# A transformer step with 32 experts: earlier requests at the start, a first norm in halves, and a last expert added by a 0/1 matmul

### What is the reference?

```python
sh1, sc1, ga1, sh2, sc2, ga2 = split(silu(c) @ w_ada + b_ada, 6)      # c: 1 + 8 rows
h = rms_norm(x, g_norm1) * (1 + sc1) + sh1
q_sb, k_sb, v_sb, q_mb, k_mb, v_mb, g_sb, g_mb = split(h @ w_in)      # k, v are outputs too
x = x + ga1 * merge(attend(...))            # stick-breaking and MoBA, sample rows over cached pages
h2 = rms_norm(x, g_norm2) * (1 + sc2) + sh2
top_logit, top_e = top_k(h2 @ w_router + b_router, 4)
gate = softmax(top_logit)
ffn[token] = sum over its 4 experts e of gate * (swiglu(h2 @ w_gu[e] + b_gu[e]) @ w_down[e] + b_down[e])
y = x + ga2 * ffn                           # y_prompt, y_sample
```

### What was edited?

Start: SyncE no longer waits for the constants and c before the first w_ada load; the small loads are ordered anew (bias and gains get a semaphore of their own); TensorE multiplies the first two w_ada chunks before it transposes x; the first norm, the high part (ScalarE) and the low part (VectorE) of its rows are made in two halves, and the first projection waits for the first half only, then at its middle for the second. Modulation chunk 2 is transposed into bank 3, and the fifth projection waits for modulation 2 of 3, the sixth for the third. Attention: the prompt steps of the first two groups come later beside the value matmuls, and ScalarE does the exponentials of the sample rows before the prompt copies. Experts: eleven small chores (x1 transposed back, ga2 laid out by rows, weighted biases, all summed into `base`) run after experts with few rows instead of after the last. End: the last expert's rows are not scattered (zeros are written to their places before); they go to `y_last`, 128 x 1024 with zeros elsewhere, and TensorE adds them by a 0/1 matrix `token_hot`; the table is read back as soon as the last expert's chunks have been used; VectorE adds rows in pairs, and TensorE adds the two sums by an identity matmul into the same PSUM banks.

```diff
+CHORES = [("gates", 0, 0)] + [("gain", kind, hf) for kind in range(2) for hf in range(2)]
+CHORES += [("base", i, hf) for i in range(NT) for hf in range(2)]
+_quiet = [it for it in range(4, NE - 1) if WAYS[it] > 1 and WAYS[it + 1] > 1]
+assert len(_quiet) >= len(CHORES) and WAYS[NE - 1] == 4
+CHORE_AFTER = dict(zip(_quiet, CHORES))
...
-            sp.wait_ge(in_const, 16)
-            sp.wait_ge(in_c, 16 * 5)
...
-            for i in (2, 0, 1):
-                a, n = TILES[i]
-                dst = ring[0:n, 2 * i:2 * i + 2, :].rearrange("p s c -> p (s c)") if i < 2 else last_rows[0:n, :]
-                sp.dma_start(dst, Y4[TOPK * a:TOPK * (a + n), :].rearrange("(p k) n -> p (k n)", k=TOPK)
-                             ).then_inc(back[i], 16)
-            sp.wait_ge(y_ready, 1)
-            sp.dma_start(o["y_prompt"][0, 0:P, :], acc[:, 0, :]).then_inc(y_out, 16)
-            sp.wait_ge(y_small, 1)
-            sp.dma_start(o["y_sample"].rearrange("b t n -> (b t) n"), acc[0:NSM, 2, :]).then_inc(y_out, 16)
-            sp.wait_ge(y_ready, 2)
-            sp.dma_start(o["y_prompt"][0, P:NPR, :], acc[:, 1, :]).then_inc(y_out, 16)
+            for i, (a, n) in enumerate(TILES):
+                sp.wait_ge(chunks_used, (NE - 1) * EXP_CHUNKS + 2 * i + 2)
+                sp.dma_start(wide[0:n, 2 * i:2 * i + 2, :].rearrange("p s c -> p (s c)"),
+                             Y4[TOPK * a:TOPK * (a + n), :].rearrange("(p k) n -> p (k n)", k=TOPK)).then_inc(back[i], 16)
+            for i, (a, n) in enumerate(TILES):
+                sp.wait_ge(y_ready, i + 1)
+                dst = o["y_prompt"][0, a:a + n, :] if i < 2 else o["y_sample"].rearrange("b t n -> (b t) n")
+                sp.dma_start(dst, base[0:n, i, :]).then_inc(y_out, 16)
...
+                if it + 1 == NE - 1:
+                    pool.indirect_dma_start(
+                        Y4.rearrange("t (h n) -> (t h) n", h=4),
+                        bass.IndirectOffsetOnAxis(ap=rows_of[:, (NE - 1) % 3, 0:1], axis=0), zeros, None,
+                        bounds_check=NTOK * TOPK * 4 - 1, oob_is_err=False).then_inc(zeroed, 16)
+                if 0 <= it < NE - 1:
...
-            act.wait_ge(h_ready, 1)
-            act.activation(hP[0], hT[:, :, :], ACT.Copy).then_inc(hp_high, 1)
+            for n in range(2):
+                act.wait_ge(h_ready, n + 1)
+                act.activation(hP[0][:, 4 * n:4 * n + 4, :], hT[:, 4 * n:4 * n + 4, :], ACT.Copy).then_inc(hp_high, 1)
...
-                for j in pair:
-                    copies_of(j)
                 if gi == 0:
                     softplus(Z, T1, dl_ready)
                 exponentials(gi + 1)
+                for j in pair:
+                    copies_of(j)
                 copy_product(gi)
...
+                if isinstance(it, int) and it == NE - 1:
+                    act.wait_ge(last_zeroed, 1)
+                    for g in range(4):
+                        rows = slice(CAP // 4 * g, CAP // 4 * (g + 1))
+                        last = act.activation(y_last[rows, 256 * g:256 * g + 256], PS[rows, 4, 0:256], ACT.Copy,
+                                              scale=gate_of[rows, at:at + 1])
+                    last.then_inc(y_scaled, 1)
...
-                chain(TT(hT[:, :, :], xT[:, :, :], rst.unsqueeze(1).to_broadcast([P, DT, NTOK]), ALU.mult))
-                sh = modT[:, 3 * k * DT:(3 * k + 1) * DT, :]
-                for m in range(DT):
-                    last = TS(hT[:, m, 0:NPR], hT[:, m, 0:NPR], gs[:, k, m, 0:1], sh[:, m, 0:1], ALU.mult, ALU.add)
-                hs = hT[:, :, NPR:NTOK].rearrange("p m (b t) -> p m b t", t=NNEW)
-                shape = [P, DT, NSEQ, NNEW]
-                chain(TT(hs, hs, gs[:, k, :, 1:9].unsqueeze(3).to_broadcast(shape), ALU.mult))
-                TT(hs, hs, sh[:, :, 1:9].unsqueeze(3).to_broadcast(shape), ALU.add).then_inc(h_ready, 1)
+                for half in ((slice(0, 4), slice(4, DT)) if k == 0 else (slice(0, DT),)):
+                    n = half.stop - half.start
+                    chain(TT(hT[:, half, :], xT[:, half, :], rst.unsqueeze(1).to_broadcast([P, n, NTOK]), ALU.mult))
+                    if half.start:
+                        low_part_of_rows(slice(0, 4))
+                    sh = modT[:, 3 * k * DT:(3 * k + 1) * DT, :]
+                    for m in range(half.start, half.stop):
+                        last = TS(hT[:, m, 0:NPR], hT[:, m, 0:NPR], gs[:, k, m, 0:1], sh[:, m, 0:1], ALU.mult, ALU.add)
+                    hs = hT[:, half, NPR:NTOK].rearrange("p m (b t) -> p m b t", t=NNEW)
+                    shape = [P, n, NSEQ, NNEW]
+                    chain(TT(hs, hs, gs[:, k, half, 1:9].unsqueeze(3).to_broadcast(shape), ALU.mult))
+                    TT(hs, hs, sh[:, half, 1:9].unsqueeze(3).to_broadcast(shape), ALU.add).then_inc(h_ready, 1)
+
+            def low_part_of_rows(half):
+                dve.wait_ge(hp_high, 1 + half.start // 4)
+                TT(hP[1][:, half, :], hT[:, half, :], hP[0][:, half, :].bitcast(F32), ALU.subtract).then_inc(hp_low, 1)
 
             norm(0)
-            dve.wait_ge(hp_high, 1)
-            TT(hP[1], hT[:, :, :], hP[0].bitcast(F32), ALU.subtract).then_inc(hp_low, 1)
+            low_part_of_rows(slice(4, DT))
...
+            def dve_chore(kind, i, hf):
+                if kind != "base":
+                    return
+                n, m = CHORES.index((kind, i, hf)), TILES[i][1]
+                part = base[0:m, i, 512 * hf:512 * hf + 512]
+                dve.wait_ge(chore_fill, n + 1)
+                dve.wait_ge(chore_done, n)
+                dve.wait_ge(h2_out, 32)
+                chain(TT(part, PS[0:m, 7, :], ga2n[0:m, i // 2, 512 * hf:512 * hf + 512], ALU.mult))
+                chain(TT(part, PS[0:m, 5, :], part, ALU.add))
+                dve.sem_inc(chore_done, 1)
...
+                if it + 1 == NE - 1:
+                    dve.wait_ge(info_ready, NE)
+                    for i, (a, m) in enumerate(TILES):
+                        last = TS(token_hot[:, i, :], iota, token_at[:, i:i + 1], None, ALU.is_equal)
+                    last.then_inc(hot_ready, 1)
...
+            def rows_back(i, m):
+                return wide[0:m, 2 * i:2 * i + 2, :].rearrange("p s (k n) -> p (s k) n", n=D)
+
             for i, (a, m) in enumerate(TILES):
-                biased = h2n[0:m, i, :]
-                dve.wait_ge(bd_fill, i + 1)
-                chain(TT(c3(biased, 512), PS[0:m, BIAS_BANKS[i]:BIAS_BANKS[i] + 2, :], c3(ga2n[0:m, i // 2, :], 512), ALU.mult))
-                chain(TT(acc[0:m, i, :], acc[0:m, i, :], biased, ALU.add))
-            dve.sem_inc(acc_ready, 1)
-            for i in range(2):
                 dve.wait_ge(back[i], 16)
-                rows = ring[:, 2 * i:2 * i + 2, :].rearrange("p s (k n) -> p (s k) n", n=D)
-                chain(TT(rows[:, 0:2, :], rows[:, 0:2, :], rows[:, 2:4, :], ALU.add))
-                chain(TT(rows[:, 0, :], rows[:, 0, :], rows[:, 1, :], ALU.add))
-                chain(TT(rows[:, 0, :], rows[:, 0, :], ga2n[:, 0, :], ALU.mult))
-                chain(TT(acc[:, i, :], acc[:, i, :], rows[:, 0, :], ALU.add))
-                dve.sem_inc(y_ready, 1)
+                rows = rows_back(i, m)
+                TT(rows[:, 0:2, :], rows[:, 0:2, :], rows[:, 2:4, :], ALU.add).then_inc(pairs_ready, 1)
+            for i, (a, m) in enumerate(TILES):
+                dve.wait_ge(tail_fill, i + 1)
+                scaled = rows_back(i, m)[:, 2, :]
+                chain(TT(c3(scaled, 512), PS[0:m, TAIL_BANKS[i]:TAIL_BANKS[i] + 2, :], c3(ga2n[0:m, i // 2, :], 512), ALU.mult))
+                TT(base[0:m, i, :], base[0:m, i, :], scaled, ALU.add).then_inc(y_ready, 1)
...
-            pe.wait_ge(set_copy, 8)
-            for k in range(DT):
+            pe.wait_ge(set_copy, 1)
+            for k in range(2):
+                modulation(0, k)
+            pe.wait_ge(in_x, 32)
+            for n in range(6):
+                turn_tokens(n)
+            for k in range(2, DT):
...
+                    if q == 2:
+                        pe.wait_ge(hp_low, 2)
...
                 if at == 4:
+                    pe.wait_ge(mod_ready, 2)
+                if at == 5:
                     pe.wait_ge(mod_ready, 3)
...
-            BESIDE = [{1: (turn_prompt, 2 * gi), 2: (prompt_values, 2 * gi),
-                       4: (turn_prompt, 2 * gi + 1), 5: (prompt_values, 2 * gi + 1)} for gi in range(2)]
-            BESIDE += [{hh: ((turn_prompt, prompt_values)[hh % 2], 4 + hh // 2) for hh in range(8)}]
+            BESIDE = [{5: [(turn_prompt, 2 * gi)], 6: [(prompt_values, 2 * gi), (turn_prompt, 2 * gi + 1)],
+                       7: [(prompt_values, 2 * gi + 1)]} for gi in range(2)]
+            BESIDE += [{hh: [((turn_prompt, prompt_values)[hh % 2], 4 + hh // 2)] for hh in range(8)}]
...
+            def pe_chore(kind, i, hf):
+                m = (P, NSM)[i] if kind == "gain" else TILES[i][1]
+                if chores[0]:
```

(107 more changed lines are left out.)

59 lines of the change are left out of this document (17 added, 42 removed).

### What did one profiled run look like?

One profiled execution on the slowest core, in us unless ns is written; L12 is line 12 of the kernel. 1 busy time (PEld: TensorE's weight loads), 2 busy tenths in 40 slices (PEclk: granted clock), 3 DMA queues, 4 the chain that ended last, 5 costly groups with the idle time before them and its releaser, 6 DMA issues.

```text
span 1687.6 us, 21658 instructions
## 1 busy us (share of the span) xinstructions
PE 1378.4 (82%) x8263; PEld 724.2 (43%) x8263; DVE 407.9 (24%) x775; ACT 287.8 (17%) x498; POOL 305.5 (18%) x289
## 2 busy tenths in 40 slices
PE   5697976787899768998989899898988989877763
PEld 2356753343589634343433434343343434322221
DVE  2256244534112442111111102111111111100006
ACT  1222443334143110100000101100010010000001
POOL 1345522231157110100101010100101010000003
PEclk9898997898899779999999999999999999986665
DMA  9663776696554738999999999999999999999963
GB/s 338 247 250 137 272 257 228 222 337 212 200 176 149 277 110 279 409 410 409 409 409 409 397 409 399 410 405 384 409 398 409 360 409 409 388 409 407 406 273 140
DMA packets 159403, 547.06 MB, mean 324 GB/s; under 512 B 14575, under 2 KB 14695, under 8 KB 155906
## 3 DMA queue, kind: packets, MB, share of 16 engines
q1 hardware_dynamic: 141856, 496.93, 76.7%
q0 software_dynamic: 16544, 45.72, 7.5%
q10 hardware_dynamic: 898, 3.01, 0.5%
HBM read 540.35 MB, written 13.63 MB: 328 GB/s over the span
## 4 chain that ended last, share of the span: by engine, by line
PE 50%; DMA 18%; SPq 17%; DVE 7%; ACT 4%; issue 3%; POOL 1%; ACTq 0%; POOLq 0%; DVEq 0%
PE PS L1488 44%; DMA wide<-in_w_gu 11%; SPq L505 9%; SPq L508 7%; PE PS L1655 4%; DMA ring<-in_w_in 3%; DMA wide<-in_w_down 2%; SPq L513 1%; DMA arena<-token_rows,rows_of 1%; ACT arena L969 1%; DMA arena<-in_x_sample 1%; PE PS L1818 1%; PE PS L1631 0%; DVE arena L1154 0%; DMA ring<-in_cache_mb_v 0%
## 5 line engine op out<-in xcount | busy, mean ns | idle before, releaser
L1488 PE MATMUL PS<-wide,arena 128*32 128x256 f32 (+2 forms) x4416 | 794.0, 509 | 93.4 <-DMA wide<-in_w_gu 55.8
L1488 PEld LDWEIGHTS PS<-wide,arena 128*32 128x32 f32 (+2 forms) x4416 | 322.9, 140 | 535.1 <-issue 328.9
L648 POOL DMA_INDIRECT choice_rows<-arena,rows_of x32 | 32.7, 1022 | 722.9 <-ACT arena L983 418.6
L582 POOL TENSOR_TENSOR WL<-ring,WL 128x1024 fp32r<-128x1024 f32 x48 | 117.9, 2467 | 147.7 <-ACT WL L725 147.6
L1488 PE MATMUL PS<-WH,WL 128*128 128x288 f32 x768 | 109.6, 305 | 13.5 <-issue 8.6
L1488 PEld LDWEIGHTS PS<-WH,WL 128*128 128x128 f32 x768 | 108.0, 197 | 17.3 <-issue 11.3
L969 ACT ACTIVATE arena<-PS 128x128 f32<-128x128 f32 (+2 forms) x64 | 24.5, 397 | 383.4 <-PE PS L1818 383.4
L725 ACT ACTIVATE WL<-ring 128x1024 fp32r<-128x1024 f32 x56 | 58.2, 1056 | 165.7 <-DMA ring<-in_w_in 97.0
L1386 DVE COPY small<-PS 128x1 f32<-128x1 f32 x32 | 5.1, 158 | 331.3 <-PE PS L1488 331.3
L1488 PE MATMUL PS<-WL,WH 128*128 128x512 f32 (+1 forms) x288 | 70.0, 402 | 17.1 <-DVE WH L1087 10.5
L1655 PE MATMUL PS<-cst,ring 128*128 128x128 f32 x512 | 65.6, 285 | 16.7 <-ACT arena L817 9.2
(11 more groups left out here) (271 smaller groups left out, 1102.0 us busy)
## 6 DMA issues: line engine op xcount, KB each, us to landing
wide<-in_w_gu SPq DMA_DIRECT2D x256, 1024.0 KB, 18.0
wide<-in_w_down SPq DMA_DIRECT2D x128, 1024.0 KB
ring<-in_w_ada SPq DMA_DIRECT2D x24, 1024.0 KB, 7.1
ring<-in_w_in SPq DMA_DIRECT2D x20, 1024.0 KB, 8.1
ring<-in_cache_sb_k SPq DMA_DIRECT2D x32, 256.0 KB, 4.8
ring<-in_cache_sb_k POOLq DMA_DIRECT2D x32, 256.0 KB, 5.6
ring<-in_cache_sb_v SPq DMA_DIRECT2D x32, 256.0 KB, 3.7
ring<-in_cache_sb_v POOLq DMA_DIRECT2D x32, 256.0 KB, 4.7
```

The source lines that it names most:

```text
L582: pool.tensor_tensor(low, raw_half(h), high.bitcast(F32), ALU.subtract).then_inc(mix_low, 1)
L648: pool.indirect_dma_start(Y4.rearrange("t (h n) -> (t h) n", h=n), bass.IndirectOffsetOnAxis(ap=rows_of[:, at, 0:1], axis=0), yb[:, 0:D // ...
L1488: return T.matmul(out, lhsT, rhs, start=start, stop=stop, skip_group_check=True)
```

### What were the times without the change?

| what | value |
|---|---|
| median of 3 runs | 1684.99 us (1682.88 to 1687.78) |
| the profiled execution's own time | 1689.25 us |
| its span | 1687.6 us |
| TensorE matmul busy | 1378.4 us (82%) |
| VectorE / ScalarE / GpSimd busy | 407.9 / 287.8 / 305.5 us |
| moved by DMA | 547.06 MB, mean 324 GB/s |

### What was predicted before the run?

Outside the expert weights, a serial chain of waits before the experts and a VectorE chain after them were taken to set the pace. Savings of 10 + 8 + 2 + 17 = 37 us gave 1648 us, range 1634 to 1664 us.

### Did it help?

Change in run time: -2.9%.

The changed kernel took 1634.88 us (median of 4 runs, 1631.53 to 1641.22) against 1685.17 us of the kernel before (4 runs): ratio 0.9706, 95% interval 0.9672 to 0.9739, so about 50 us faster. The profiled execution took 1641.22 us, the longest of the four; its span is 1639.5 us against 1687.6 us, so the two profiles lie 48.1 us apart.

The account below looks back on a forecast made before the run.

Parts of the forecast that it names:

- Start: Before the first projection: earlier w_ada load and refilled slots, plus halved copy and low part, to save 10 us.
- I estimate the first w_in load 7 us sooner: Before the first projection: w_ada issued ahead of x and two chunks multiplied first refill slots early, 7 us sooner.
- The second part of the step: Ahead of the first projection: ScalarE's copy and VectorE's 4.17 us low part are halved, about 3 us more.
- Projections: TensorE's 8.56 us wait for modulation 2 before the fifth projection moves to the sixth: minus 8 us.
- Attention: The shuffled prompt steps were put at minus 2 us.
- Experts: Eleven chores of about 2 us in experts of few rows, where TensorE waits for weights, were taken as free.
- Tail: After the last expert: rows stream in beside the last weights, 36 matmul instructions take 23 us, VectorE 2.5; 17 us sooner.
- The other side: Chores delay weight slots (33 us), rows read back delay weights (10 us), loads compete with x: about 1703 us; slower, chance 0.03.

### Why was the prediction right or wrong?

The time, 1634.9 us, lies at the lower edge of the range given (1634 to 1664 us); the forecast of 1648 us was 13 us too high. The main cause of the measured 50 us is the sum of two: 21.1 us less between the copy of the last result and the end (45.85 to 24.78 us), and 15.1 us less in the first two attention groups (132.41 to 117.35 us). The forecast added up 37 us. That the time still fell inside the range is in part luck: one term was 9 us too high and another 13 us too low, and they partly cancelled.

- **Start, forecast 10 us, measured 0.6 (-0.2 to 3.6 over six profiles with this start): the step "I estimate the first w_in load 7 us sooner" failed.** That load ended its wait 2.9 us later instead (50.5 against 47.6 us). The estimate let the weights begin 6.5 us earlier and left the constants and x where they had been; but with 4 MB of weights asked for in the same moment the constants were waited for until 13.98 us and x until 22.99 us (before: 14.60), and TensorE, in program order, could not free slots meanwhile: from 23 to 34 us the DMA engines carried 264 and then 214 GB/s where they had carried 418 and 426. With the weights held back again the constants were there by 8.10 us and x was no longer waited for, and the kernel took 1635.2 us, the same. The second part of the step, 3 us by halving ScalarE's copy and VectorE's low part, held: 8.3 us from the landed weights to the first matmul became 4.8. The Trainium skill, page "DMA: Bandwidth & Descriptors", section "Queues, rings and completion order", says that each DMA engine goes round-robin between the queue rows that have work. By that rule small loads on one queue are stretched by a bulk load on another, and the trace agrees (the constants were waited for until 13.98 us with the weights asked for at 0.85 us).
- **Projections, forecast 8 us, measured 6.2 (5.6 to 9.9 over seven profiles).** TensorE's 8.56 us wait ahead of the fifth projection went as foreseen (the row before names no releaser, but VectorE's modulation sum ends 0.2 us ahead of the matmul): from the transposes ahead of the fifth projection to the keys it is 34.0 us instead of 43.2, which is 9.2 us. Between the first projection and those transposes 3.0 us were lost in the profiled execution (87.8 to 90.8 us). They are hardly the change's doing: of the seven profiles with this part of the program five took 87.2 to 88.9 us there, and two 90.8 and 91.4.
- **Attention, forecast 2 us, measured 15.1: the term that was most undersized, put down without a reason.** Over the five profiles with both parts of the change it is 15.1 to 18.6 us. TensorE's two waits for prompt weights, 17.8 us together in the trace of before, could be read there and were not added up. They are not the gain itself, though: the wait for value pages grew from 3.2 to 14.7 us in their place. The 15.1 us are 9.8 us less idle time and 5.3 us less time for the same matmuls. With the steps back at their old places alone the kernel took 1655.2 us, and these two groups 133.8 us. With ScalarE's old order alone it took 1650.7 us: the first group lost its whole gain (67.9 us), the second kept it (57.6 us). So late steps make the gain, and in the first group only together with the exponentials moved ahead of the copies.
- **Experts, forecast free: right.** 1026.15 us with the eleven chores in them, 1025.94 us with all of them behind the last expert, 1025.82 us before. How long a chore is did not matter: 2 us each were forecast with no row behind them, and the longer ones took 4.7 us each in a row.
- **Tail, forecast 17 us, measured 21.1.** The mechanism was right, and TensorE's part was sized too high: 36 instructions at 0.64 us (23 us) took 17.9 us, 0.50 each. The 0.64 us came from a stretch with a granted clock of 0.73; here the first 12 instructions took 7.2 us at 0.76, and the last 24 took 10.7 us at 1.00. The 2.1 us from the copy of the last result to the first of them had no term. Two parts are priced by runs. With the last expert scattered and the table read after it, the tail is 32.8 us, so reading early and adding by a 0/1 matmul bring 8.0 us net. With the sums on VectorE it is 30.0 us, so the identity matmuls bring 5.2 us. Both prices are up to 1.3 us lower against the other profiles with the changed tail (up to 26.1 us), and by the medians they are 7.3 and 4.0 us. The rest, about 8 us, is mostly the chores: VectorE's first sum of table rows began 20.3 us behind the copy of the last result before, right behind its last chore, and 12.3 us behind it in the kernel with the chores moved and the last expert still scattered. That is read from the traces; no run moves the chores alone. GpSimd's leaving the end brought next to nothing by itself: with all sums on VectorE that engine needed 21.7 us for three tiles, where it needed 22.4 us for two before. With the chores in a row after the last expert the kernel took 1670.5 us, but that form is slower than the one of before.
- **The other side.** Of the three ways to a slower kernel (chores that delay weight slots, a table read that holds up the last weights, early loads that compete with x), one came true in part: the loads compete with x. The chores delayed nothing that can be measured. The table read early did not hold up the last weights measurably either: the experts' stretch is as long as with the table read late (1026.15 and 1026.46 us).

About 4.8 us more came between the second group and the experts, mostly as shorter waits for cached pages and weights there (from the last group's transposed weights to the branch matmuls 54.1 us instead of 57.7); the cause was not isolated, but the shorter time stands in all profiles of the variants (52.1 to 55.7 us).

### What carries over to other kernels?

Before pricing a moved step, add up the waits of the in-order engine in front of it over all repetitions: moving two waits of 9 us in the middle of this kernel brought 15 us, where the whole tail brought 21. Then ask what the engine will wait for next: 11.5 of the 17.8 us came back as waits for pages, but as waits in which the loads run. A wait that keeps a ring of buffers in use also keeps loads from being asked for (for 12.8 us in the first group here). A step moved later on one engine can need the engine that serves it reordered too, as in the first group, or the wait only changes its name. Asking for bulk data sooner gained nothing here, where the small loads that open the chain share the DMA engines with it.

### What did the hardware show beyond expectation?

VectorE beside GpSimd: in the kernel before, an addition of 128x1024 elements that takes 1.22 us alone took 5.40 us and its successors 3.24 us while GpSimd ran its own additions on 32 rows (6.64 and 3.20 us each). With the same sums on VectorE and GpSimd idle, every one took 1.22 us. Timeline of the kernel before:

```profile
1662.04 6.64 POOL L682 TENSOR_TENSOR arena<-arena 32x2048 f32<-32x2048 f32 x1 [17.95 <-DVEq L1472]
1662.05 2.29 DVE L1476 TENSOR_TENSOR ring<-ring 128x2048 f32<-128x2048 f32 x1 [0.15 <-DVE arena L1471]
1664.37 5.40 DVE L1477 TENSOR_TENSOR ring<-ring 128x1024 f32<-128x1024 f32 x1
1668.76 3.20 POOL L683 TENSOR_TENSOR arena<-arena 32x1024 f32<-32x1024 f32 x1
1669.81 3.24 DVE L1478 TENSOR_TENSOR ring<-ring,arena 128x1024 f32<-128x1024 f32 x1
```

VectorE's additions end 1.09 us after GpSimd's (1669.77 behind 1668.68 us, 1673.05 behind 1671.96 us), which is about what they take alone: as if each stood still until GpSimd was done, and then ran. The Trainium skill, page "SBUF — State Buffer", section "SBUF: two separate sides", calls the port pair that the two share an exclusive lock, held for the whole instruction; it names a VectorE operation with two SBUF inputs beside a GpSimd operation that reads SBUF, as here. These rows agree with it.

Start times are less even than one would think: seven profiles with the same first 50 us of program, but for one wait, began the first projection between 52.28 and 56.03 us, and they were not even behind it either: 121.2 to 125.5 us from there to the keys. A profile that is 4 us shorter says nothing of a change by itself. The experts' stretch, some 1026 us long, agrees better: within 1 us in five of the seven, 2 to 4 us longer in the other two.
